# Token stores issued by ScalarE, one shared raw buffer filled during scans and attention, and other load orders in a two-layer trunk

## What was changed

Stores of token tiles move from GpSimd's queue to ScalarE, which waits for its own copy and then issues the store; the projections no longer wait at their end for these stores, and the scan blocks wait for them before the loads that need them. One `raw` buffer is held by the whole trunk. After the input projection it takes the queries of the first attention pair (layer 0), and then the first two tiles of w_out, loaded during attention (layer 0) or the linear scans (layer 1). In the linear scans the table of spans, the gates, the queries and the keys of the first unit are loaded in parts, the first unit's first, and the table is rounded in two parts. In the feed-forward part the first two tiles of w_down are loaded before the wait for the gate of the last tile but one.

```diff
         def w_source(v_):
-            return w_raw[:, v_ % 2, :].rearrange("p (a n) -> p a n", a=KH)
+            return (raw if v_ < 2 else w_raw)[:, v_ % 2, :].rearrange("p (a n) -> p a n", a=KH)
+
+        def w_arrival(v_):
+            return (w_first[v_], 16 * (l + 1)) if v_ < 2 else (w_arrived[v_ % 2], 16 * (v_ // 2))
...
                 def load_w(v_):
-                    if v_ >= 2:
+                    if v_ >= 4:
                         sp.wait_ge(w_lo_done, v_ - 1)
...
-                for v_ in range(2):
+                for v_ in range(2, 4):
                     load_w(v_)
                 for k in range(KT):
                     if by_token:
@@ -467,9 +470,7 @@
                     else:
                         sp.wait_ge(y_lo_done, k + 1)
                     sp.dma_start(x_t[:, k, :], x_from[:, k, :]).then_inc(x_in[k], 16)
-                    if k == 1:
-                        load_w(2)
-                        load_w(3)
+                sp.wait_ge(w_lo_done, 2)
                 for buffer, source, arrived in ahead:
                     sp.dma_start(buffer, source).then_inc(arrived, 16)
...
-                    act.wait_ge(w_arrived[v_ % 2], 16 * (v_ // 2 + 1))
+                    act.wait_ge(*w_arrival(v_))
...
@@ -851,7 +852,8 @@
                 def load_down(j):
                     n, f, home, _ = loads[j]
                     if j < 2:
-                        sp.wait_ge(lo_done, ACTS * FT)
+                        sp.wait_ge(lo_done, ACTS * (FT - 1))
+                        sp.wait_ge(summed, 4 * (FT - 1))
                     else:
                         sp.wait_ge(dn_lo_done, j - 1)
                     sp.dma_start(dn_raw(j), d["w_down"][l, f]).then_inc(dn_in[j % 2], 16)
...
+                    if t == last:
+                        for j in range(2):
+                            load_down(j)
                     if t >= 1:
                         store_gate(t - 1)
                 for n, (b, f, j, _) in enumerate(steps):
                     if n == 6:
                         store_gate(last)
-                    if j is not None:
+                    if j is not None and j >= 2:
                         load_down(j)
                     load_gate(n)
...
                             .then_inc(k_out, 1)
+                        act.wait_ge(k_out, n + 1)
+                        act.dma_start(d["u0_tok"][i, :, c * TC:(c + 1) * TC],
+                                      out_t[:, 1, n % 2 * TC:(n % 2 + 1) * TC]).then_inc(k_stored[n % 2], 16)
...
-                for n in range(n_tok * NT):
-                    c, i = divmod(n, NT)
-                    pool.wait_ge(k_out, n + 1)
-                    pool.dma_start(d["u0_tok"][i, :, c * TC:(c + 1) * TC], out_t[:, 1, n % 2 * TC:(n % 2 + 1) * TC])\
-                        .then_inc(k_stored[n % 2], 16)
                 for j in range(2):
                     pool.wait_ge(t_stored[j], 64)
-                    pool.wait_ge(k_stored[j], 16 * (n_tok * NT // 2))
                 pool.wait_ge(g_ready, 1)
...
                 ada.load_small(sp)
+                for a in range(2):
+                    sp.wait_ge(stored[a], 16 * (d["w0_tok"].shape[0] * NT // 2))
                 for n in range(ada.slots):
                     ada.load(sp, n)
                 sp.dma_start(z[:, :, :], d["u0_tok"][:, :, 0:SSD_W].rearrange("t p n -> p t n")).then_inc(z_in, 16)
                 sp.wait_ge(s_done, 2)
                 sp.dma_start(d["o_ssd"], state[:, 0:2, :]).then_inc(out, 16)
-                for buffer, source, arrived in ahead:
+                for buffer, source, arrived in given.ahead:
                     sp.dma_start(buffer, source).then_inc(arrived, 16)
                 for n in range(ada.slots, KT):
                     ada.load(sp, n)
...
+                pool.wait_ge(xw_done, n_steps)
+                for e in range(2):
+                    pool.memset(given.q_first[64 - 64 * e:128 - 64 * e, :, e, :], 0.0).then_inc(given.q_first_blank, 1)
                 Scope.clear_ended(pool)
...
-    def __init__(self, s, d):
+    def __init__(self, s, d, raw):
+        self.q_first = raw[:, :, :].rearrange("p a n -> p (a n)").rearrange("p (r e c) -> p r e c", e=2, c=GRID_W)
+        self.q_first_in, self.q_first_blank = s.sem("q_first_in"), s.sem("q_first_blank")
...
+        self.ahead += [(self.q_first[64 * e:64 * e + 64, :, e, :],
+                        d["u0_t"][0, 64 * e:64 * e + 64, CTX:TOK].rearrange("p (r c) -> p r c", c=GRID_W), self.q_first_in)
+                       for e in range(2)]
...
+        def q_two(p):
+            return q_rest[:, p - 1, :, :, :] if p else given.q_first
...
-                for p in range(PAIRS):
+                for p in range(1, PAIRS):
                     for e in range(2):
...
+                sp.wait_ge(scored, GRID_H)
+                for buffer, source, arrived in ahead:
+                    sp.dma_start(buffer, source).then_inc(arrived, 16)
                 sp.wait_ge(kept, 32)
...
-                    if p == 1:
+                for p in range(1, PAIRS):
+                    if p == 2:
                         Scope.clear_ended(pool)
                     for e in range(2):
-                        pool.memset(q_two[64 - 64 * e:128 - 64 * e, p, :, e, :], 0.0).then_inc(blank, 1)
+                        pool.memset(q_two(p)[64 - 64 * e:128 - 64 * e, :, e, :], 0.0).then_inc(blank, 1)
...
-                    if r == 0:
+                    if r == 0 and p == 0:
+                        pe.wait_ge(given.q_first_in, 32)
+                        pe.wait_ge(given.q_first_blank, 2)
+                    elif r == 0:
                         pe.wait_ge(q_in[p], 32)
-                        pe.wait_ge(blank, 2 * p + 2)
-                    q = q_two[:, p, r, :, :].rearrange("p e c -> p (e c)")
+                        pe.wait_ge(blank, 2 * p)
+                    q = q_two(p)[:, r, :, :].rearrange("p e c -> p (e c)")
...
+                        act.wait_ge(tok_out, n + 1)
+                        act.dma_start(d["u1_tok"][i, :, c * TC:(c + 1) * TC], out_tok[:, n % 2, :])\
+                            .then_inc(k_stored[n % 2], 16)
...
+        def span_raw(way):
+            return f[:, 2 * way, :, :].rearrange("p r n -> p (r n)")[:, 0:ROWS * P]
...
-                sp.dma_start(f[:, 0, :, :].rearrange("p r n -> p (r n)")[:, 0:2 * ROWS * P], d["lin_spans"])\
-                    .then_inc(spans_in, 16)
+                sp.dma_start(span_raw(FWD), d["lin_spans"][:, 0:ROWS * P]).then_inc(spans_in[FWD], 16)
+                sp.dma_start(g_hi[:, 0, 0:UW].bitcast(F32), d["lin_g_hi"][0, :, 0:UW]).then_inc(g_first, 16)
+                sp.dma_start(g_lo[:, 0, 0:UW].bitcast(F32), d["lin_g_lo"][0, :, 0:UW]).then_inc(g_first, 16)
+                sp.dma_start(span_raw(BWD), d["lin_spans"][:, ROWS * P:2 * ROWS * P]).then_inc(spans_in[BWD], 16)
                 sp.wait_ge(zeroed, 1)
                 for it in range(2 * LIN_PAIRS):
                     pair, way = divmod(it, 2)
                     a = it % 2
                     done = per_item * (it - 1)
+                    if it == 2:
+                        for buffer, source, arrived in preload:
+                            sp.dma_start(buffer, source).then_inc(arrived, 16)
                     if it >= 2:
                         sp.wait_ge(summed, turn_of["e", done - 1, PIECE_ORDER[-1]] + 1)
-                    sp.dma_start(g_hi[:, a, :].bitcast(F32), d["lin_g_hi"][it]).then_inc(g_in[a], 16)
-                    sp.dma_start(g_lo[:, a, :].bitcast(F32), d["lin_g_lo"][it]).then_inc(g_in[a], 16)
+                    rest = slice(UW if it == 0 else 0, TOK)
+                    if it == 0:
+                        sp.dma_start(q[:, 0, 0:UW], d["lin_q"][0, :, 0:UW]).then_inc(qk_first, 16)
+                        sp.dma_start(k[:, 0, 0:UW], d["u1_t"][0, :, 0:UW]).then_inc(qk_first, 16)
+                    sp.dma_start(g_hi[:, a, rest].bitcast(F32), d["lin_g_hi"][it, :, rest]).then_inc(g_in[a], 16)
+                    sp.dma_start(g_lo[:, a, rest].bitcast(F32), d["lin_g_lo"][it, :, rest]).then_inc(g_in[a], 16)
...
-                    sp.dma_start(q[:, a, :], d["lin_q"][pair] if pair < 2 else d["u1_t"][pair])\
+                    sp.dma_start(q[:, a, rest], (d["lin_q"][pair] if pair < 2 else d["u1_t"][pair])[:, rest])\
                         .then_inc(qk_in[a], 16)
-                    sp.dma_start(k[:, a, :], d["u1_t"][pair] if pair < 2 else d["lin_k"][it - 4])\
+                    sp.dma_start(k[:, a, rest], (d["u1_t"][pair] if pair < 2 else d["lin_k"][it - 4])[:, rest])\
                         .then_inc(qk_in[a], 16)
                     if it == 0:
+                        n_stored = d["w1_tok"].shape[0] * NT
+                        for i in range(2):
+                            sp.wait_ge(stored[i], 16 * ((n_stored + 1 - i) // 2))
                         sp.dma_start(mask[:, :, :, :], d["lin_mask"]).then_inc(masks_in, 16)
...
```

(77 more changed lines are left out.)

## The computation

```python
def run_layer(x, cvec, l, cache):
    mods = silu(cvec) @ w_ada[l] + b_ada[l]
    sh1, sc1, g1, sh2, sc2, g2 = split(mods, 6)
    h = rms(x, norm_w[l, 0]) * (1 + sc1) + sh1
    y, new = mixer(h, cache, *mixer_weights[l])   # l=0: u = h @ w_in; [SSD scan || neighbourhood attention] @ w_out
    x = x + g1 * y                                # l=1: u = h @ w_in; [GLA scan || HGRN scan] @ w_out
    h = rms(x, norm_w[l, 1]) * (1 + sc2) + sh2
    x = x + g2 * conv_ffn(h, ffn_w_up[l], ffn_conv_w[l], ffn_conv_b[l], ffn_w_down[l])
    return x, new

def conv_ffn(h, w_up, conv_w, conv_b, w_down):
    a, b = split(dwconv(h @ w_up, conv_w, conv_b), 2)
    return (silu(a) * b) @ w_down
```

## The kernel as it stood

| | before |
|---|---|
| median of three runs | 3496.36 us |
| the profiled execution, its time | 3490.47 us |
| its span | 3488.7 us |
| TensorE matmul busy | 3230.8 us, 93% |
| VectorE, ScalarE, GpSimd busy | 1862.2, 1415.1, 501.5 us |
| TensorE stretches 404 to 411, 557 to 568 and 2128 to 2144 us | 0.05 of 7, 3.41 of 11, 0.22 of 16 us busy |
| granted clock in these; and from 386 to 404 and 2060 to 2128 us, where TensorE is busy | 0.82, 0.50, 0.63; 1.00, 1.00 |
| last token store of layer 0 issued, and first SyncE load of ssd | 404.82 us, 411.14 us |
| last token store of layer 1 issued, and first SyncE load of linear_scans | 2128.78 us, 2135.47 us |
| layer 0, last gate store before the down products, and first w_down load | issued 1417.71 and 1418.07 us |
| period of a token tile in lin_project, and ScalarE's copy in it | 2.88 us, 0.38 us |

### One profiled run, no edit

One profiled execution on the slowest core, in us unless ns is written; L12 is line 12 of the kernel. 1 busy time (PEld: TensorE's weight loads), 2 busy tenths in 40 slices (PEclk: granted clock), 3 DMA queues, 4 the chain that ended last, 5 costly groups with the idle time before them and its releaser, 6 DMA issues. The chain is left out here.

```text
span 3488.7 us, 57657 instructions
## 1 busy us (share of the span) xinstructions
PE 3230.8 (93%) x23164; PEld 2960.5 (85%) x23164; DVE 1862.2 (53%) x3213; ACT 1415.1 (41%) x2414; POOL 501.5 (14%) x442
## 2 busy tenths in 40 slices
PE   5999997889599999999899997999975999999998
PEld 3998755669599999999679996877775999999998
DVE  4321265445777777533523102677657777776432
ACT  4353114774533333322426313455546333333322
POOL 0001372000122222000000011111100322220000
PEclk8999998999799999999889998999987999999999
DMA  6124441005222221544544313222142222223643
GB/s 226 37 77 175 146 175 34 2 13 177 66 76 73 69 70 62 188 148 150 233 151 153 134 49 139 76 85 86 43 143 93 67 77 76 76 76 103 204 159 122
DMA packets 149881, 376.12 MB, mean 108 GB/s; under 512 B 23472, under 2 KB 82864, under 8 KB 141552
## 3 DMA queue, kind: packets, MB, share of 16 engines
q1 hardware_dynamic: 141456, 345.29, 29.1%
q0 software_dynamic: 8160, 27.14, 2.1%
HBM read 292.03 MB, written 80.35 MB: 107 GB/s over the span
## 5 line engine op out<-in xcount | busy, mean ns | idle before, releaser
L89 PE MATMUL ffn__pair<-hf__acts,ffn__w_hi 128*128 128x288 f32 x2464 | 727.0, 295 | 66.0 <-DVE ffn__w_lo L1044 66.0
L91 PE MATMUL ffn__pair<-hf__acts,ffn__w_hi 128*128 128x288 f32 x2464 | 729.1, 296 | 0.0
L90 PE MATMUL ffn__pair<-hf__acts,ffn__w_lo 128*128 128x288 f32 x2464 | 727.6, 295 | 0.0
L89 PEld LDWEIGHTS ffn__pair<-hf__acts,ffn__w_hi 128*128 128x128 f32 x2464 | 464.3, 188 | 67.6 <-DVE ffn__w_lo L1044 67.6
L91 PEld LDWEIGHTS ffn__pair<-hf__acts,ffn__w_hi 128*128 128x128 f32 x2464 | 464.2, 188 | 0.0
L90 PEld LDWEIGHTS ffn__pair<-hf__acts,ffn__w_lo 128*128 128x128 f32 x2464 | 464.1, 188 | 0.0
L89 PE MATMUL ffn__pair<-hf__acts 128*128 128x384 f32 x1056 | 354.7, 336 | 10.3 <-DVE hf__acts L1091 10.3
L90 PE MATMUL ffn__pair<-hf__acts 128*128 128x384 f32 x1056 | 354.4, 336 | 0.0
L91 PE MATMUL ffn__pair<-hf__acts 128*128 128x384 f32 x1056 | 354.3, 335 | 0.0
L1077 DVE SCALAR_TENSOR_TENSOR all__x_t<-all__x_t 128x127 f32<-128x127 f32 x352 | 271.2, 812 | 29.4 <-ACT all__x_t L946 29.2
L933 ACT ACTIVATE ffn__w_hi<-all__x_t 128x512 fp32r<-128x512 f32 x198 | 125.4, 634 | 381.0 <-PE ffn__pair L91 364.8
(11 more groups left out here) (350 smaller groups left out, 6906.3 us busy)
## 6 DMA issues: line engine op xcount, KB each, us to landing
hf__raw<-w_down SPq DMA_DIRECT2D x100, 512.0 KB, 3.7
ffn_g<-all__x_t SPq DMA_DIRECT2D x44, 576.0 KB, 3.2
ffn__raw_odd<-ffn_g SPq DMA_DIRECT2D x132, 192.0 KB, 3.8
hf__raw<-w_up SPq DMA_DIRECT2D x44, 512.0 KB, 4.7
in__ada_w<-w_ada SPq DMA_DIRECT2D x16, 1024.0 KB, 5.0
out__w_raw<-w_out SPq DMA_DIRECT2D x32, 512.0 KB, 3.7
n1a__ada_w<-w_ada SPq DMA_DIRECT2D x16, 1024.0 KB, 8.1
hm__raw<-w_t SPq DMA_DIRECT2D x27, 512.0 KB, 4.3
```

The costliest lines, as they stand in the source:

```text
L89: pe.matmul(out, w_hi, v_lo, start=first, stop=False)
L90: pe.matmul(out, w_lo, v_hi, start=False, stop=False)
L91: return pe.matmul(out, w_hi, v_hi, start=False, stop=last)
```

## On the chip

Change in run time: -1.2%.

The changed kernel took 3455.84 us, the median of four executions (3445.82 to 3531.89), against 3491.49 us before (also four executions: the three of before the prediction and one more). The ratio is 0.9883 with a 95% interval from 0.9856 to 0.9911, or 41 us less (31 to 50); it leaves out the execution of 3531.89 us, which had a mean granted clock of 0.938. A second comparison gave 0.9903 (0.9876 to 0.9931), or 34 us less. The seven executions left have a median of 3457.5 us.

The account below looks back on a forecast made before the run. TensorE, busy 93% of the span, was taken to set the pace, with gains only in its waits: 5.5 + 5 + 2.5 + 7.5 + 4 + 6 = 30.5 us off 3496, less 2 for reappearing waits, giving 3468 us (range 3454 to 3482).

Parts of the forecast that it names:

- the sum: Over the whole kernel, removed TensorE waits at block starts add up to 30.5 us off 3496.
- The block ends after the projections return 5 and 5.5 us: End of the input projections: dropping the wait for last stores returns 5 of 7.1 us (layer 0), 5.5 of 6.16 (layer 1).
- The spans in halves return 2.5 us: Start of the linear scans: loading and rounding the span table in halves brings the first matmul 2.5 us earlier.
- The queries loaded ahead return 7.5 us: Start of attention: the query preload removes 7.5 of TensorE's 8.2 us wait.
- The output projections return 2.5 and 1.5 us: Output projections: weights are there at once but splitting remains; 2.5 us less in layer 1, 1.5 in layer 0.
- The down products return 6 us: Down products: with w_down early the gate tile arrives last; about 3 of 5.2 us per layer go, 6 in all.
- 2 us are taken off for waits that reappear: Whole kernel: 2 us are deducted from the gain for waits reappearing behind the ones removed.
- ScalarE has room for the store issues: Token tiles: ScalarE's store issues lie off the path, in a 2.88 us token period with 0.38 filled by its copy.
- The rival of 58 us more: 72 token tiles: ScalarE's stores free staging buffers late, TensorE stalls 0.8 us each; 3524 us; chance of slower 0.03.

## Afterwards

### Why the prediction was too small

The forecast was 3468 us, 28.5 us less than before, with a range of 3454 to 3482. Measured were 41 us less (ratio 0.9883, interval 0.9856 to 0.9911) and, in a second comparison, 34 us less (0.9903). Against 3491.5 us the first is 3450.6 us, below the range; the median of seven executions of the changed kernel is 3457.5 us, inside it. Direction and mechanism of the waits were right, the size was too small.

**The main cause** of the gain is that token stores no longer leave from GpSimd. With them alone moved to ScalarE the kernel took 3472.9 us, 18 us less (12 to 24), half of the whole gain; the early down weights and the shared buffer, each taken alone, could not be told from nothing (0.9992 with 0.9968 to 1.0016, 0.9990 with 0.9975 to 1.0005). It removes three waits of TensorE: 5.8 us at the start of the first scan, 5.9 us at the start of the linear scans, and 4.8 us in the token tiles. It is the engine that counts, more than the wait at the block's end: with GpSimd still issuing and no wait for the stores in its block, it stood 4.4 us after the last one before the next block began, where it had stood 6.2, and the kernel took 3487.5 us (0.9981, 0.9964 to 0.9998). What it does there is a DRAIN instruction at the end of the block, 4.1 to 4.5 us with its 50 stores in the projection of layer 1, and 1.2 us with the 14 that are left when the token stores go; ScalarE's takes 0.16 us.

**The step that failed** is that the sum counted only the time in which TensorE stands idle, and so took the time in which it is busy as fixed. That time depends on the granted clock, for which the sum had no term. In the profiled executions the sum came out: TensorE's idle time fell from 257.9 us to 230.4 and 227.2 in the two of the changed kernel, 27.5 and 30.6 us less, and its busy time did not fall (3230.8 to 3231.2 and 3233.7). But these two were the slowest of its seven executions, at a mean clock of 0.958; the seven had 0.9626 on average, against 0.9573 before, and their mean time was 37 us less. In the kernel with the whole change except the loads in parts at the start of the linear scans, profiled at 0.964, TensorE was busy for 11.6 us less with the same work:

```profile
PE 3219.2 (93%) x23164; PEld 2952.6 (85%) x23164; DVE 1867.4 (54%) x3213; ACT 1415.8 (41%) x2414; POOL 460.9 (13%) x370
```

That the waits alone came out so close is in part luck, since errors of both signs cancelled in them. Point by point:

- *The block ends after the projections return 5 and 5.5 us.* Right: 5.8 and 5.9.
- *The sum had no term for the token tiles themselves.* Wrong by omission. The wait table of the kernel before has 4.8 us in which TensorE waited for ScalarE's copy of a token tile; GpSimd issued the stores in program order, and the first two token stores, whose tiles were copied from 276.8 and 281.0 us on, stood behind the store of the last key tile until 288.0 us, with both staging buffers full. With the stores on ScalarE the wait is gone; with GpSimd still issuing it was 5.0 us.
- *The spans in halves return 2.5 us.* The first matmul of the linear scans did wait 3.2 to 3.8 us less, but it was worth nothing that could be measured: without the split the kernel took 3460.2 us (0.9897), with it 0.9883 and 0.9903.
- *The queries loaded ahead return 7.5 us.* Too large: the wait fell from 8.2 to 3.4 us, 4.8. What is left is the end of the scan block, whose last ScalarE work runs until 555.3 us, 3.0 us after the last matmul; no load is to blame for it.
- *The output projections return 2.5 and 1.5 us.* Right: 2.3 and 1.3.
- *The down products return 6 us.* The waits fell by 7.4 us (10.3 to 2.9), and the gate tile became the last arrival, as said. In the profiled execution with this part alone the two feed-forward stages were 11 us shorter; 3.4 and 6.8 us of half clock at the down products went too, of which at most half, an estimated 5 us, can be time gained. In its ten timed executions, spread over 36 us, this did not show in the median.
- *2 us are taken off for waits that reappear.* Right kind, too small. The waits that fell come to 36.1 us, and TensorE's idle time fell by 27.5 and 30.6, so 5 to 9 us came back. Among them, the modulation weights in the first scan are now waited for 3.5 to 4.0 us, 0.2 us before, and those in the norm of layer 1 15.4 to 16.5 us, 13.8 before.
- *ScalarE has room for the store issues.* Right: an issue takes 0.33 us, and the input projection of layer 1 lasted 359.0 us with the stores moved, and 359.0 without. The rival of 58 us more is refuted.

How much time goes with the clock the executions of one kernel show: 37 of the kernel before ran from 3480.5 to 3514.3 us at mean clocks from 0.961 to 0.950, all but one of them in at most 3500.2. A straight line through them (worked out here: 3489.9 us at 0.958, and 2.9 us less for each 0.001 more; they scatter by 3.2 us about it) stands beside the profiles in this table. The last two columns say how much less TensorE was idle and busy in the profiled execution than in that of before (257.9 and 3230.8 us):

| kernel | executions | mean clock | less than the line, us | less idle, us | less busy, us |
|---|---|---|---|---|---|
| whole change | 7 | 0.9626 | 22.1 | 27.5 and 30.6 | -0.4 and -2.9 |
| without the split loads | 6 | 0.9615 | 20.4 | 21.2 | 11.6 |
| stores alone | 5 | 0.9596 | 13.0 | 15.3 | 4.2 |
| down weights alone | 10 | 0.9564 | 6.0 | 2.3 | 5.6 |
| shared buffer alone | 10 | 0.9587 | 1.5 | 0.3 | 2.4 |
| wait moved, GpSimd issues | 10 | 0.9587 | 1.6 | -1.6 | 2.3 |

The line must not be read as a split of the 37 us into 22 by waits and 15 by clock. The mean clock is taken over idle time too, and TensorE often stands idle at half clock: 151.0 us in the profile of before, 130.2 and 128.5 us in those of the changed kernel (worked out from the clock records and TensorE's busy intervals). Taking away 21 us of idle time at half clock raises the mean clock by 0.003 without making one matmul faster, and the line books that to the clock. Of the 0.0053 by which the mean clock rose, some 0.002 are left for a faster TensorE; at 2.9 us for each 0.001 that is an estimate of 6 to 7 us beside the 27 to 31 us of idle time, together 33 to 38 of the 37 us. The line is also stretched: the changed kernel's fastest executions had 0.966 and 0.967, and none of the 37 had more than 0.961. By the line the three parts add up to 20.5 us, and the kernel that holds these three stands at 20.4; with 5 to 10 executions each that scatter by 2 to 5 us, so close an agreement is luck. By idle time they add up to 17.9 us, against 21.2.

That the change itself raises the clock is shown in one place: at the down products there is a stretch of half clock in both layers in each of the four profiles without the early weights, and none in the four with them. For the rest of the rise it was not tried. The Trainium skill, "TensorE: Matmul & The Clock Gate" (Part 1: The HAM clock gate), says the clock depends on how busy TensorE has been recently; the trace agrees: from 557 to 568 us, where TensorE was busy for 3.4 of 11 us, the granted clock was 0.50, which is 1.2 GHz, and from 2060 to 2128 us, where it was busy throughout, 1.00, which is 2.4 GHz.

What stays open: where the faster timed executions of the changed kernel (3445 to 3448 us, clock 0.966) save their time, since none of them was profiled; why the profiled executions with split loads fall to 0.71 in the 26.5 us after the first score product; and whether the waits that came back were lengthened by the change or were short by chance in the one profile of before.

### What to carry to other kernels

Look who issues the last store of a stage, not only who waits for it: with GpSimd issuing, the end of a block was held by 4.0 and 4.4 us even with no wait in the program, and with ScalarE the next block began 0.75 us after the last issue did. Read TensorE's whole wait table before adding up a change, for a queue in program order holds things that no diff names; afterwards compare its total idle time, since 8.4 us of removed waits came to 0.3 us less idle time in one part here. Where the time of one kernel moves by 20 us with the mean granted clock, a forecast of removed waits needs a second term, for TensorE's busy time. Do not read that term from the mean clock alone: it rises already when idle time at half clock is removed.

### What the hardware showed that was not expected

GpSimd, with nothing left to wait for, stood 4.39 us after its last store of the linear projection before it entered the next block, in a DRAIN whose length went with the number of stores it had issued (0.71, 1.20, 3.65 and 4.14 us with 8, 14, 44 and 50). ScalarE issued such a store in 0.33 us, its DRAIN took 0.16 us, and the block changed 0.75 us after the issue began (2106.55 to 2107.30). The mean granted clock of one and the same kernel differed between executions (0.955 to 0.961 in 36 of the 37 before), and 20 us of time went with it. In the changed kernel the best executions had 0.966 and 0.967, which none of the 37 before reached.
